# Attention of a two-layer hybrid transformer on TensorE: projections ahead of the units, mask inside the maximum, transposes three units behind

## The edit

Nine things are altered. (1) Query, key and value projections of the latent heads are put into eight PSUM banks before the first unit and into banks 4 to 7 in steps 0 to 2; bank 7 no longer takes any of them later. `qm` and `km` hold all eight heads. (2) The shared rope rows of the keys are copied for two heads by ScalarE and for the other six by VectorE. (3) The mask matmuls go; the maximum, one reduction over both heads before, becomes one `tensor_tensor_reduce` for each head, which also writes the negated masked scores to `probs` in SBUF. (4) The exponentials read `probs` and write it in place. (5) The scores wait for the maximum of unit s-2, no longer for its exponentials. (6) The transposes come three units behind the scores and ahead of them in a step. (7) The product of `rinv` with the gates goes; the scaling takes two scalars. (8) Four blocks of the output weights are split during the attention instead of one, and three partial products of the output projection run in the last steps instead of one. (9) The layers are written out twice instead of looped.

```diff
+T_LAG = 3
-PT_FIRST_MLA = (0, 2)
-VALUES_FIRST = (4, 6)
-PT_FIRST_NSA = (0, 1, 2)
+FIRST_PROJ = [("q", 0, 0), ("k", 0, 1), ("q", 1, 2), ("q", 2, 3), ("k", 1, 4), ("q", 3, 5), ("v", 0, 6), ("v", 1, 7)]
+STEP_PROJ = [[("v", 2, 4), ("v", 3, 5)], [("q", 4, 6), ("k", 2, 7), ("q", 5, 4)], [("q", 6, 5), ("k", 3, 6), ("q", 7, 7)]]
+FILL = 3
+WOUT_STEP = [U_MLA + 4 * T, U_MLA + 5 * T, U_MLA + 6 * T, U_MLA + 7 * T]
...
-            with pe.Fori(0, L) as l:
+            for l in range(L):
...
# ScalarE
-                for n in range(4):
-                    last = activate(km[NOPE:P, 2 * n, :], ps[0:2 * ROPE, 3, :], ACT.Copy)
+                for n in range(2):
+                    last = activate(km[NOPE:P, n, :], ps[0:2 * ROPE, 3, :], ACT.Copy)
...
                 def exps(u):
                     act.wait_ge(max_done, at(max_done, l, u + 1))
-                    if u >= 3:
-                        act.wait_ge(t_done, at(t_done, l, u - 2))
-                    sc = score_banks(u)
                     for s in range(2):
-                        last = activate(probs[:, u % 3, s, 0:n], sc[:, s, :], ACT.Exp,
+                        row = probs[:, u % 3, s, 0:n]
+                        last = activate(row, row, ACT.Exp, scale=-1.0,
                                         bias=nmax[:, u % 4, s:s + 1], accum_out=rsum[:, u % 4, s:s + 1])
...
# VectorE
+                dve.wait_ge(lat_hi, at(lat_hi, l, 4))
+                for n in range(2, H):
+                    last = v.tensor_copy(km[NOPE:P, n, :], km[NOPE:P, 0, :])
+                last.then_inc(kpe_done, 1)
 
                 def row_max(u):
-                    v.tensor_reduce(nmax[:, u % 4, :], score_banks(u), AX, ALU.max, negate=True)\
-                        .then_inc(max_done, 1)
+                    if u >= 3:
+                        dve.wait_ge(t_done, at(t_done, l, u - 2))
+                    sc = score_banks(u)
+                    for s in range(2):
+                        last = v.tensor_tensor_reduce(probs[:, u % 3, s, 0:n], sc[:, s, :], causal[:, S - n:S], -1.0, -NEG,
+                                                      ALU.add, ALU.min, nmax[:, u % 4, s:s + 1])
+                    last.then_inc(max_done, 1)
...
                 def scale_probs(u):
-                        tt(rgate[:, u % 4, :], rinv[:, u % 4, :], gates[:, i, c:c + BR + 1:BR],
-                           ALU.mult).then_inc(dve_chain, 1)
-                        dve.wait_ge(dve_chain, ch.next())
+                        if u < U_MLA:
+                            last = v.tensor_scalar(row, row, r[:, s:s + 1], None, ALU.mult)
+                        else:
+                            last = v.tensor_scalar(row, row, r[:, s:s + 1], gates[:, i, c:c + 1], ALU.mult, ALU.mult)
...
# TensorE
                 def scores(u):
                     if u >= 2:
-                        pe.wait_ge(exp_done, at(exp_done, l, u - 1))
+                        pe.wait_ge(max_done, at(max_done, l, u - 1))
...
-                        if u < U_MLA or 2 * n > S:
-                            last = mm(sc[:, s, n - P:n], ident_b[:, :], causal_b[:, :], start=False, stop=True)
-                    if u >= U_MLA and 2 * n <= S:
-                        last = mm(sc[:, :, n - P:n], ident_b[:, :],
-                                  causal_b[:, :].unsqueeze(1).broadcast_to([P, 2, P]), start=False, stop=True)
...
                 for s in range(U + LAG):
+                    if 0 <= s - T_LAG < U:
+                        turn(s - T_LAG)
                     if s < U:
                         scores(s)
...
+                    if s < len(STEP_PROJ):
+                        for job in STEP_PROJ[s]:
+                            project(*job)
...
-                        if s % T == 1:
-                            keys(pair, 7)
-                        else:
-                            queries(2 * pair + (s % T) // 2, 7)
...
-                    if 0 <= s - 2 < U:
-                        turn(s - 2)
...
+                    if s >= U and s - U < FILL:
+                        pe.wait_ge(max_done, at(max_done, l, U))
+                        pe.wait_ge(lo_done, split(l, POS_WOUT + s - U))
+                        for t in range(2):
+                            project_out(t, s - U, [ht_hi[:, s - U, :], ht_lo[:, s - U, :]], s == U, False)
```

More of the change, by code:

```diff
@@ L348, in hybrid_layers @@
         k_ready = sem("k_ready")
+        kpe_done = sem("kpe_done")
         q_ready = sem("q_ready")
@@ L585, in rotate @@
                 return tt(v, m0, m1, ALU.add)
-            with pool.Fori(0, L) as l:
+            for l in range(L):
                 ch.layer(l)
@@ L679, in _ @@
             act.dma_start(ident[:, :], a["c_ident"]).then_inc(ident_loaded, 16)
-            for tile, name in consts:
+            act.dma_start(causal[:, S - P:S], a["c_causal"]).then_inc(const_loaded, 16)
+            for tile, name in consts[1:]:
                 act.dma_start(tile[tuple(slice(None) for _ in tile.shape)], a[name]).then_inc(const_loaded, 16)
@@ L700, in _ @@
             act.wait_ge(const_ready, 3)
-            with act.Fori(0, L) as l:
+            for l in range(L):
                 ch.layer(l)
@@ L761, in k_rows, with v_rows, evac_proj @@
                     for e in range(2):
-                        last = activate(km[0:NOPE, 4 * (pair % 2) + 2 * e, :], ps[e * NOPE:(e + 1) * NOPE, bank, :], ACT.Copy)
+                        last = activate(km[0:NOPE, 2 * pair + e, :], ps[e * NOPE:(e + 1) * NOPE, bank, :], ACT.Copy)
                     last.then_inc(k_ready, 1)
-                k_rows(0, 1)
-                for n in range(T):
-                    t = T - 1 - n
+                def v_rows(n, bank):
                     act.wait_ge(v_acc, at(v_acc, l, n + 1))
-                    activate(vm[:, t, :], ps[:, 4 + t, :], ACT.Copy).then_inc(v_ready, 1)
+                    activate(vm[:, n, :], ps[:, bank, :], ACT.Copy).then_inc(v_ready, 1)
+                def evac_proj(kind, n, bank):
+                    if kind == "k":
+                        k_rows(n, bank)
+                    if kind == "v":
+                        v_rows(n, bank)
+                for job in FIRST_PROJ:
+                    evac_proj(*job)
                 def exps(u):
@@ L814, in _ @@
                 for s in range(U + LAG):
[L815 to L819, removed]
+                    if s < len(STEP_PROJ):
+                        for job in STEP_PROJ[s]:
+                            evac_proj(*job)
+                    if 0 <= s - T_LAG < U:
+                        evac_pt(s - T_LAG)
                     if s < U:
@@ L855, in _ @@
                         activate(pct[:, g, :], ps[:, 7, :], ACT.Copy).then_inc(pct_ready, 1)
-                    if s == U_MLA + 4 * T:
-                        split_hi(act, l, POS_WOUT)
-                for k in range(1, KD):
+                    if s in WOUT_STEP:
+                        split_hi(act, l, POS_WOUT + WOUT_STEP.index(s))
+                for k in range(len(WOUT_STEP), KD):
                     split_hi(act, l, POS_WOUT + k)
@@ L976, in add_x @@
                 tt(xt, xt, ps[:, 2 * t:2 * t + 2, :], ALU.add).then_inc(x_done, 1)
-            with dve.Fori(0, L) as l:
+            for l in range(L):
                 ch.layer(l)
@@ L1055, in q_rows, with evac_proj @@
                     dve.wait_ge(qk_acc, at(qk_acc, l, 3 * (n // 2) + (1, 3)[n % 2]))
-                    tt(qm[:, 2 * (n % 4), :], ps[:, bank, :], table[:, :], ALU.mult).then_inc(q_ready, 1)
-                q_rows(0, 0)
-                q_rows(1, 2)
+                    tt(qm[:, n, :], ps[:, bank, :], table[:, :], ALU.mult).then_inc(q_ready, 1)
+                def evac_proj(kind, n, bank):
+                    if kind == "q":
+                        q_rows(n, bank)
+                for job in FIRST_PROJ:
+                    evac_proj(*job)
+                dve.wait_ge(lat_hi, at(lat_hi, l, 4))
+                for n in range(2, H):
+                    last = v.tensor_copy(km[NOPE:P, n, :], km[NOPE:P, 0, :])
+                last.then_inc(kpe_done, 1)
                 def row_max(u):
@@ L1137, in _ @@
                         row_max(s)
+                    if s < len(STEP_PROJ):
+                        for job in STEP_PROJ[s]:
+                            evac_proj(*job)
+                    if 0 <= s - 1 < U:
+                        scale_probs(s - 1)
                     if s - 1 in ITEM_STEP:
@@ L1184, in _ @@
                         out_lo(H // 2 + pair, 6 + pair % 2)
-                    if s == U_MLA + 4 * T + 1:
-                        split_lo(dve, l, POS_WOUT)
-                for k in range(1, KD):
+                    if s - 1 in WOUT_STEP:
+                        split_lo(dve, l, POS_WOUT + WOUT_STEP.index(s - 1))
+                for k in range(len(WOUT_STEP), KD):
                     split_lo(dve, l, POS_WOUT + k)
@@ L1273, in _ @@
             pe.wait_ge(const_ready, 4)
+            pe.wait_ge(ident_loaded, 16)
```

(60 more changed lines are left out.)

62 lines of the change are left out of this document (13 added, 49 removed).

## The program it belongs to

```python
for l in range(DEPTH):                      # DEPTH = 2, SEQ = 512, D_MODEL = 1024
    proj = rms_norm(x, attn_norm[l]) @ w_in[l]
    # latent attention (8 heads): q, k, v from normed latents of 256 and 128 columns
    q  = rms_norm(q_lat, q_norm) @ w_uq;  kv = rms_norm(kv_lat, kv_norm) @ w_ukv
    o_mla = softmax(causal(q k^T * scale)) v            # k has 64 own + 32 shared rope columns
    # sparse attention (8 query heads, 2 key/value heads): compressed, selected and window branch
    o_nsa = g0 * o_cmp + g1 * o_slc + g2 * o_win        # slc and win see all causal keys at S = 512
    x = x + concat(o_mla, o_nsa) @ w_out[l]
    x = x + conv_ffn(rms_norm(x, ffn_norm[l]))
return rms_norm(x, final_norm)
```

## Baseline

| what | before |
|---|---|
| time, median of 3 runs | 1406.0 us |
| profiled execution: its own time / span | 1404.06 us / 1402.4 us |
| TensorE (PE) busy in the span | 1305.6 us (93%) |
| VectorE (DVE) busy | 729.7 us (52%) |
| ScalarE (ACT) busy | 641.1 us (46%) |
| GpSimd (POOL) busy | 65.6 us (5%) |
| chain that ended last, by engine | PE 82%, DVE 6%, issue 5%, ACT 5% |
| mean granted TensorE clock | 0.989 |

### Its profile

How to read it: one execution, slowest core, us unless ns; L and a number is a source line. 1 busy time by engine, 2 the same in 40 slices (tenths; PEclk the granted TensorE clock), 3 DMA queues, 4 the chain that set the end, 5 groups by cost and what they waited for, 6 DMA issues and landing times.

```text
span 1402.4 us, 19807 instructions
## 1 busy us (share of the span) xinstructions
PE 1305.6 (93%) x6690; PEld 1053.8 (75%) x6690; DVE 729.7 (52%) x1160; ACT 641.1 (46%) x1155; POOL 65.6 (5%) x153
## 2 busy tenths in 40 slices
PE   5997878999999999999999978799999999999995
PEld 5995555678888888888889755566888888887884
DVE  6435477735555555533362446775355555554333
ACT  4335466725454454422352636575345445443232
POOL 1003001001000000000000401100000000000000
PEclk9999999999999999999999999999999999999998
DMA  6330100033333333322133110001233333333311
GB/s 206 104 96 2 60 1 1 16 120 88 90 90 94 111 95 90 120 90 90 52 102 104 45 61 1 1 16 33 89 105 90 106 104 90 90 102 109 101 48 60
DMA packets 121492, 107.69 MB, mean 77 GB/s; under 512 B 3874, under 2 KB 110980, under 8 KB 121424
## 3 DMA queue, kind: packets, MB, share of 16 engines
q1 hardware_dynamic: 119200, 102.71, 24.1%
q0 software_dynamic: 1360, 3.45, 0.9%
q10 hardware_dynamic: 864, 0.66, 0.1%
HBM read 104.71 MB, written 2.10 MB: 76 GB/s over the span
## 4 chain that ended last, share of the span: by engine, by line
PE 82%; DVE 6%; issue 5%; ACT 5%; DMA 1%; SPq 0%; DVEq 0%; ACTq 0%
PE ps L1269 23%; PE ps L1271 23%; PE ps L1270 23%; PE ps L1429 3%; PE ps L1407 2%; PE ps L1464 2%; ACT probs L778 2%; DMA raw<-in_w_in_dram 1%; PE ps L1413 1%; DVE x L976 1%; ACT probs_t L788 1%; PE ps L1414 1%; DVE probs L1082 1%; PE ps L1453 1%; PE ps L1505 1%
## 5 line engine op out<-in xcount | busy, mean ns | idle before, releaser
L1269 PE MATMUL ps<-ht_hi,w_hi 128*128 128x512 f32 (+2 forms) x776 | 298.5, 385 | 18.8 <-DVE v_operand L1106 5.5
L1271 PE MATMUL ps<-ht_hi,w_lo 128*128 128x512 f32 (+2 forms) x776 | 297.2, 383 | 0.0
L1270 PE MATMUL ps<-ht_lo,w_hi 128*128 128x512 f32 (+2 forms) x776 | 297.0, 383 | 0.0
L532 DVE TENSOR_TENSOR w_lo<-raw,w_hi 128x1024 fp32r<-128x1024 f32 (+4 forms) x196 | 218.0, 1140 | 110.9 <-ACT w_hi L525 102.9
L525 ACT ACTIVATE w_hi<-raw 128x1024 fp32r<-128x1024 f32 (+4 forms) x196 | 186.6, 983 | 109.2 <-PE ps L1271 103.8
L1214 DVE SCALAR_TENSOR_TENSOR conv<-ps,cols,conv 128x510 f32<-128x510 f32 (+1 forms) x176 | 127.6, 745 | 180.0 <-ACT conv L880 174.0
L1269 PEld LDWEIGHTS ps<-ht_hi,w_hi 128*128 128x128 f32 x776 | 146.2, 188 | 51.3 <-issue 22.4
L1271 PEld LDWEIGHTS ps<-ht_hi,w_lo 128*128 128x128 f32 x776 | 146.4, 189 | 27.9
L1270 PEld LDWEIGHTS ps<-ht_lo,w_hi 128*128 128x128 f32 x776 | 146.3, 189 | 27.3
L1269 PE MATMUL ps<-w_hi,ht_hi 128*128 128x430 f32 (+1 forms) x392 | 147.8, 377 | 6.1 <-DVE ht_lo L963 5.4
L1270 PE MATMUL ps<-w_lo,ht_hi 128*128 128x430 f32 (+1 forms) x392 | 145.3, 371 | 0.0
(11 more groups left out here) (174 smaller groups left out, 1595.1 us busy)
## 6 DMA issues: line engine op xcount, KB each, us to landing
raw<-in_ffn_w_up_dram SPq DMA_DIRECT2D x88, 512.0 KB, 4.2
raw<-in_ffn_w_down_dram SPq DMA_DIRECT2D x44, 512.0 KB, 3.6
raw<-in_w_in_dram SPq DMA_DIRECT2D x32, 430.0 KB, 3.4
raw<-in_w_out_dram SPq DMA_DIRECT2D x16, 512.0 KB, 4.7
raw<-in_nsa_cmp_w_dram SPq DMA_DIRECT2D x8, 512.0 KB, 4.2
x<-in_x_dram SPq DMA_DIRECT2D x4, 512.0 KB, 6.2
out_dram<-probs SPq DMA_DIRECT2D x4, 512.0 KB, 2.6
raw<-in_mla_w_uq_dram SPq DMA_DIRECT2D x4, 384.0 KB, 3.4
```

The source lines that it names most:

```text
L532: last = nc.vector.tensor_tensor(d(w_lo)[:, :, d0:d1], r(raw)[:, :, r0:r1], d(w_hi)[:, :, d0:d1].bitcast(F32), ALU.subtract)
L1269: mm(o, lhs[0], rhs[0], start=start, stop=False)
L1270: mm(o, lhs[0], rhs[1], start=False, stop=False)
L1271: return mm(o, lhs[1], rhs[0], start=False, stop=stop)
```

## Expected

TensorE was taken to bound the kernel. Per layer, 12 us of idle time plus 5 of mask matmuls, less 2 charged, gave net 15, 30 in all: 1375 us, between 1358 and 1395.

## Timing with the edit

About level: a run takes 0.22% less time than it did.

The changed kernel took 1403.3 us (median of 20 runs, 1396.2 to 1406.0), the kernel before 1406.6 us (20 runs): a ratio of 0.9978, 95% interval 0.997 to 0.9986. That is 3.4 us or 0.24% less, where 30 us less were forecast. The profiled execution took 1406.01 us, its span is 1404.2 us.

A forecast was written before the change was run, and what follows sets the result against it.

The forecast's parts named there:

- one more unit of distance: In each layer's attention, transposes waited 9.2 us on scaled probabilities and copies of transposed ones; most of it should be hidden.
- 12 us of idle time: TensorE in the attention of one layer: 12 of its 28 to 30 idle us expected back.
- Projections ahead of the units: First products of projections waited 8.1 us on copies freeing shared bank 7; putting them ahead takes this cause away.
- Mask and maximum: VectorE's maximum as two 690 ns passes instead of 1225 ns: 7.4 us more over 48 units, against 7.5 of gate products removed.
- The 5 us a layer for the mask matmuls: TensorE's mask matmuls show 14.4 us busy, mostly overlapping the next product; a third, 5 us, counted as gain.
- The rival in the prediction: Combined mask-and-minimum pass at half rate: VectorE needs some 60 us more a layer, becomes bound, near 1415 us; slower 0.10.

## Afterwards

### Why the prediction was wrong

The prediction was 1375 us, 30 us less; the kernel took 1403.3 us, 3.4 us less than 1406.6.

**The main cause.** The gain was there and one part of the change took most of it back. With the transposes of the probabilities, and ScalarE's copies of them, put back to their old places in the order of work and all else as changed, the kernel took 1383.9 us, 19.4 us less than the changed one. The rest of the change is thus worth 23 us against the kernel before (ratio 0.9834, 0.9817 to 0.985), and moving the transposes costs 19.4 of them.

**The step that failed** is the one on the transposes: the prediction said that "one more unit of distance should hide most of the second", the transposes' 9.2 us of waits in a layer, and counted on it for the 12 us of idle time that it took back. The edit gives TensorE no such distance. Before, the transposes of unit s-2 came last in step s, behind its scores and values; now those of unit s-3 come first in step s. With the borders of the steps rubbed out this is the same place: in both kernels the scores of units u+1 and u+2, and not those of u+3, stand between the scores and the transposes of unit u. What did move is small work. The transposes now stand behind the small products of the sparse inputs at the end of a step (and in the last steps behind partial output products), and ScalarE's copies of the transposed probabilities stand behind its copies of those products and, in most steps, behind one more unit's exponentials. The transposes of a unit go into the two PSUM banks of the unit before and must wait until ScalarE has copied that unit out. So the waits grew from 9.2 to 16.1 us, and in the latent units of the first layer from 1.3 to 6.2. In one place there a 1.27 us copy of small products stood ahead of the copy of transposed probabilities, the transposes waited 1.74 us, and the scores behind them waited too. Whether the order on TensorE or the one on ScalarE costs more was not separated. In eight late sparse units, which have no small products, the order on ScalarE alone made 20.1 against 20.0 us.

The idea of distance itself was sound. With the transposes three units behind and after the scores, which is really one unit later (in a kernel with the old mask and maximum), the waits of the transposes in the first layer fell from 12.7 to 2.6 us, and the time by 13.3 us, 7.6 us of it in the first layer's latent units, 74.3 to 66.7.

The sum of the waits is a poor measure of the loss, though. In the kernel of 1383.9 us the transposes wait 16.8 us in the first layer's attention, no less than in the changed one. What counts is where: in the latent units 3.2 instead of 6.2 us. Over the latent and sparse units of both layers that kernel is 18.1 us shorter. TensorE's busy time in them, for the same work, is 9.0 us less, which goes with the higher clock, and its idle time 9.1 us less, all of it in the latent units.

**Projections ahead of the units: the waits went as predicted, the worth is not exact.** The prediction took away the waits of the projections for the shared PSUM bank 7, 8.1 us a layer; they fell to 0. With the projections back between the units and the transposes in their old place the kernel took 1409.0 us against 1383.9, and nothing is left of the gain over the kernel before. But the latent units were then slower than before the change (83.6 and 89.1 us against 78.1 and 80.3), with VectorE's copies of the queries in another order, so by this estimate the projections' place is worth between some 11 and 25 us. It also depends on the transposes: with these moved, the same edit cost 42.7 us.

**Mask and maximum: the pass was right, the sum short, the gain not found.** A 512-column pass was put at 690 ns and takes 689. The Trainium skill, in "VectorE: DVE Perf Modes", section "The TRN2 errata", gives (N + 151) / 0.96 ns for a float32 addition of two tensors, 691 ns at 512 columns; the pass here, another operation with one input in PSUM, agrees within 2 ns. Left out were the 96 reads of the accumulator, 83 ns each, 7.9 us a layer: the maximum's groups went from 39.5 to 51.1 us, where 7.4 us more were counted. The 5 us a layer for the mask matmuls did not show up: with mask matmuls, single maximum and exponentials out of PSUM all put back the kernel took 1403.6 us, the same. That was tried with the transposes in the new place only; with them after the scores no pair of runs separates it. The rival in the prediction, a pass at half rate, did not happen. Its 60 us a layer took every pass as 512 columns wide; the 96 passes measure 43 us together, so double would be 43 more.

**The sparse units gave nothing.** The prediction took back 12 us of waits a layer without asking in which units. Eight late sparse units at the full clock took 20.5 us before, 20.1 us in the changed kernel and 20.0 us with the transposes back, although TensorE's busy time in them fell from 18.5 to 16.7 us. In these units VectorE went from 14.6 to 17.1 us busy and ScalarE from 14.2 to 16.8. Two things added there were not counted: the splits of three more blocks of output weights (1.22 us on VectorE, 1.04 us on ScalarE each) and the slower two-scalar scaling (623 against 483 ns at 512 columns). That these set the pace now is argued from busy times; no run took them out. The order scores, values, transposes, next scores, with each waiting for the copy and the maximum of units before, is the same in all three kernels and is a rival to it.

**The clock.** The prediction did not mention the granted clock. The mean fell from 0.989 to 0.969, 87 us at 1.2 GHz against 31. Had TensorE been the bound throughout, 56 us more at half speed would cost 28 us, which would explain everything; the runs say that it is not so simple. In the first layer's latent units the transposes put back gave 6.9 us, while the clock rose only from 0.89 to 0.93 in them, worth at most some 3.5 us. A useless product in each of 90 steps, some 49 us of TensorE's time, raised the mean clock to 0.980 and cost 4.6 us in all. Where the projections went back between the units, with the transposes in the new place, TensorE had more to do among the units and the clock fell to 0.956. So the low clock goes with TensorE waiting, and makes the waiting dearer: by the busy times, about half of the 18.1 us above came through it. No run held the clock and removed the waits, so which share would be left without the other is open. The Trainium skill, in "TensorE: Matmul & The Clock Gate", section "Part 1: The HAM clock gate", says the same of the direction: the throttled state is the default and activity releases it.

Not tried alone were the written-out layers, the earlier scores and the filled tail.

### What to carry to other kernels

When a software pipeline is written in steps, write out each engine's order of work with the borders of the steps rubbed out, before and after the change. "Two behind, at the end" and "three behind, at the start" are one place, and the distance that was hoped for was not there; what had really moved was small work that now stood in front, at a price of 19.4 us. Do it for every engine of the ring (matmul, maximum, exponentials, copy, transposes, matmul). Ask of each wait where it lies and not only how long it is: a kernel with 16.8 us of them in a layer was 19.4 us faster than one with 16.1. A change of several parts should be timed with each part put back, in the order that it had: here gain and loss of about 20 us each made a sum that looked like nothing.

### What the runs showed of the hardware

The granted clock can fall because of an ordering of work: the same matmuls, with only small work and copies in another order, ran at a mean of 0.969 and 0.982. Over the 20 runs of the changed kernel the clock went from 0.967 to 0.974, and the fastest run (1396.2 us) had the highest.

Scaling float32 probabilities by two per-partition scalars instead of one took 623 against 483 ns at 512 columns and 344 against 284 ns at 128. Exponentials read from SBUF instead of PSUM took longer, a mean of 553 against 528 ns over all widths; they were also written in place and with a factor of -1, and no run separates these.

The layers written out instead of looped cost nothing visible in instruction loads: the two queues of them moved 0.73 MB against 0.87 MB before.
